# Output products of six delta heads as steps of the last two segments, with the final stage inside the heads' engine functions

## The diff under test

`project_out` is gone. Its delta half is split by heads. The products of delta heads 0 to 5 (6 for each of 16 panels) become steps `W_part`, eight in segment 9 and eight in segment 10, accumulated in PSUM banks 1 and 2 and added by VectorE. The products of heads 6 and 7 (2 for each panel), the sums of squares and the norm stand at the end of the engine functions of `run_heads`, with no second block. The 16 panels of six heads are loaded into 16 places in buffers that the heads no longer need, each behind a half panel of the attention part; the last two heads' panels come in two loads. `ORDER` and `FIRST_ORDER`, which hold for all segments, are rearranged.

```diff
-def second_panels(R): ...
+EARLY_HEADS = 6
+LATE_ROWS = H - EARLY_HEADS
 ORDER = [
-    ("D_keys", 0), ("A_logits", 0), ("D_keys", 1), ("E_read", 0), ("A_bias", 0), ("D_gram", 0), ("E_state", 0), ("U_queries", 0), ("D_decay", 0),
-    ("O_part", 0), ("E_read", 1), ("D_gram", 1), ("O_part", 1), ("G_chunk", 0), ("D_product", 0), ("P_square", 0), ("D_decay", 1), ("N_turn", 0),
+    ("D_keys", 0), ("A_logits", 0), ("A_bias", 0), ("O_part", 0), ("D_keys", 1), ("D_gram", 0), ("E_read", 0), ("Z_silu", 0), ("D_decay", 0),
+    ("E_state", 0), ("U_queries", 0), ("D_gram", 1), ("D_product", 0), ("P_square", 0), ("D_decay", 1), ("G_chunk", 0), ("N_turn", 0), ("G_chunk", 1),
+    ("U_logits", 0), ("E_read", 1), ("D_gram", 2), ("U_bias", 0), ("D_product", 1), ("D_decay", 2), ("W_part", 0), ("G_chunk", 2), ("E_state", 1),
+    ("W_part", 1), ("N_turn", 1), ("E_read", 2), ("W_part", 2), ("E_state", 2), ("N_turn", 2), ("D_product", 2), ("O_part", 1), ("E_read", 3),
...
-BEHIND = {"R": -1, "N": -1, "D": 0, "A": -1, "U": 0, "F": 1, "E": 2, "P": 3, "O": H, "V": -1, "G": -1, "Z": 1}
+BEHIND = {"R": -1, "N": -1, "D": 0, "A": -1, "U": 0, "F": 1, "E": 2, "P": 3, "O": H, "V": -1, "G": -1, "Z": 1, "W": H + 1}
...
 # SyncE
-                first_halves(2, KT)
+                first_halves(2, 4)
+                for n in range(4):
+                    load_delta_panel(n)
+                for n in range(4, KT):
+                    first_halves(n, n + 1)
+                    load_delta_panel(n)
                 wait(sp, step_done, H - 1, len(SOLVES))
-                wait(sp, ds_done, H - 3, TILES)
-                for n, place in enumerate(second_panels(R)):
-                    sp.dma_start(place, io["w_out"][n, :, ROWS_TILES:, :]).then_inc(panel_loaded[len(panel) + n], 16)
+                for i, place in enumerate(last_panel):
+                    half_n = slice(i * KT // 2, (i + 1) * KT // 2)
+                    sp.dma_start(place, io["w_out"][half_n, :, KT - LATE_ROWS:, :].rearrange("n p k c -> p n k c")).then_inc(panel_loaded[len(panel) + KT // 2 + i], 16)
...
 # TensorE
+                def delta_part(h, k):
+                    n = h * KT // 2 + k
+                    if n == 0:
+                        read_out(pe, "P_out", EARLY_HEADS - 1, 0)
+                        wait(pe, step_ready, H - 1, len(SOLVES))
+                    pe.wait_ge(panel_loaded[len(panel) + n // 2], 32)
+                    if n >= 2:
+                        pe.wait_ge(delta_added, n - 1)
+                    for i in range(EARLY_HEADS):
+                        last = pe.matmul(big[:, DELTA_BANKS[n % 2], 0:OWN], delta_panel[n][:, i, :], mix[:, ROWS_TILES + i, :], start=i == 0, stop=i == EARLY_HEADS - 1)
+                    last.then_inc(delta_done, 1)
...
+                read_out(pe, "P_out", H - 1, 0)
+                pe.wait_ge(part_added, KT)
+                for n in range(KT):
+                    half_n, at = divmod(n, KT // 2)
+                    if at == 0:
+                        pe.wait_ge(panel_loaded[len(panel) + KT // 2 + half_n], 16)
+                    if n >= 4:
+                        pe.wait_ge(added, n - 3)
+                    for k in range(LATE_ROWS):
+                        last = pe.matmul(big[:, OUT_BANKS[n % 4], 0:OWN], last_panel[half_n][:, at, k, :], mix[:, KT - LATE_ROWS + k, :], start=k == 0, stop=k == LATE_ROWS - 1)
+                    last.then_inc(block_done, 1)
+                    if n >= 2:
+                        sum_squares(n - 2)
...
-        project_out(nc, io, R, C, mix, panel_loaded, sem)
```

More of the change, by code:

```diff
@@ L962, in first_panels, with delta_panels, last_panels @@
     return [R[n][i][:, 0:ROWS_TILES * P].rearrange("p (k c) -> p k c", k=ROWS_TILES) for n, i in (("yv", 0), ("yv", 1), ("yk", 0), ("yk", 1))]
[L965 to L969, removed]
+EARLY_HEADS = 6
+LATE_ROWS = H - EARLY_HEADS
+LATE_AT = [("ground", n * EARLY_HEADS * P) for n in range(4)] + [("region", REGION_AT[-1] - (4 - n) * EARLY_HEADS * P) for n in range(4)] + [
+    ("region", PLACES["gw2"][1]), ("ground", PLACES["za"][1]), ("PT", 0), ("constants", C_ALIBI), ("ground", PLACES["A0"][1]), ("region", PLACES["yk2"][1]),
+    ("ground", PLACES["decays"][1]), ("ground", PLACES["decays"][1] + EARLY_HEADS * P)]
+assert len(LATE_AT) == KT
+def delta_panels(S, C, PT):
+    spaces = {"ground": S["ground"], "region": S["region"], "constants": C, "PT": PT[:, :, :].rearrange("p t c -> p (t c)")}
+    return [spaces[s][:, at:at + EARLY_HEADS * P].rearrange("p (k c) -> p k c", k=EARLY_HEADS) for s, at in LATE_AT]
+def last_panels(S):
+    size = KT // 2 * LATE_ROWS * P
+    return [S["ground"][:, at:at + size].rearrange("p (n k c) -> p n k c", n=KT // 2, k=LATE_ROWS) for at in (PLACES["B40"][1], PLACES["TU"][1])]
 QUADS = [(0, 4), (4, 8)]
@@ L990 @@
 ORDER = [
-    ("D_keys", 0), ("A_logits", 0), ("D_keys", 1), ("E_read", 0), ("A_bias", 0), ("D_gram", 0), ("E_state", 0), ("U_queries", 0), ("D_decay", 0),
-    ("O_part", 0), ("E_read", 1), ("D_gram", 1), ("O_part", 1), ("G_chunk", 0), ("D_product", 0), ("P_square", 0), ("D_decay", 1), ("N_turn", 0),
-    ("E_state", 1), ("G_chunk", 1), ("U_logits", 0), ("D_gram", 2), ("U_bias", 0), ("D_product", 1), ("Z_silu", 0), ("O_part", 2), ("G_chunk", 2),
-    ("D_decay", 2), ("E_read", 2), ("D_product", 2), ("O_part", 3), ("N_turn", 1), ("N_turn", 2), ("U_exp", 0), ("E_state", 2), ("O_part", 4),
@@ L995 @@
[L995 to L1002, removed]
@@ L1003 @@
-    ("G_chunk", 13), ("O_part", 7), ("G_chunk", 14), ("G_chunk", 15), ("G_out", 3),
+    ("D_keys", 0), ("A_logits", 0), ("A_bias", 0), ("O_part", 0), ("D_keys", 1), ("D_gram", 0), ("E_read", 0), ("Z_silu", 0), ("D_decay", 0),
+    ("E_state", 0), ("U_queries", 0), ("D_gram", 1), ("D_product", 0), ("P_square", 0), ("D_decay", 1), ("G_chunk", 0), ("N_turn", 0), ("G_chunk", 1),
+    ("U_logits", 0), ("E_read", 1), ("D_gram", 2), ("U_bias", 0), ("D_product", 1), ("D_decay", 2), ("W_part", 0), ("G_chunk", 2), ("E_state", 1),
@@ new lines @@
+    ("W_part", 1), ("N_turn", 1), ("E_read", 2), ("W_part", 2), ("E_state", 2), ("N_turn", 2), ("D_product", 2), ("O_part", 1), ("E_read", 3),
+    ("A_logits", 1), ("P_square", 1), ("O_part", 2), ("E_state", 3), ("U_exp", 0), ("A_bias", 1), ("P_norms", 0), ("O_part", 3), ("F_first", 0),
+    ("G_chunk", 3), ("E_read", 4), ("F_first", 1), ("N_turn", 3), ("W_part", 3), ("D_mask", 0), ("A_max", 0), ("E_state", 4), ("D_mask", 1),
+    ("F_w4", 0), ("W_part", 4), ("P_scale", 0), ("N_turn", 4), ("G_out", 0), ("E_read", 5), ("W_part", 5), ("F_w4", 1), ("E_state", 5), ("W_part", 6),
@@ new lines @@
+    ("F_z4", 0), ("G_chunk", 4), ("G_chunk", 5), ("G_chunk", 6), ("R_rows", 0), ("E_read", 6), ("A_exp", 0), ("G_chunk", 7), ("U_turn_p", 0),
+    ("F_z4", 1), ("G_out", 1), ("N_squares", 0), ("G_chunk", 8), ("G_chunk", 9), ("O_part", 4), ("A_turn_p", 0), ("E_state", 6), ("F_x5", 0),
+    ("P_out", 0), ("F_x5", 1), ("U_values", 0), ("W_part", 7), ("U_scale", 0), ("E_read", 7), ("N_norms", 0), ("O_part", 5), ("F_z5", 0),
+    ("G_chunk", 10), ("A_turn_p", 1), ("E_state", 7), ("F_z5", 1), ("F_x6", 0), ("O_part", 6), ("E_read", 8), ("A_values", 0), ("O_part", 7),
@@ L1004 @@
+    ("G_chunk", 11), ("G_out", 2), ("N_gates", 0), ("G_chunk", 12), ("D_inverse", 0), ("G_chunk", 13), ("F_x6", 1), ("A_scale", 0), ("G_chunk", 14),
+    ("F_z6", 0), ("E_state", 8), ("U_turn_o", 0), ("F_z6", 1), ("F_solve", 0), ("A_turn_o", 0), ("G_chunk", 15), ("D_mask", 2), ("D_mask", 3),
+    ("F_solve", 1), ("G_out", 3), ("F_solve", 2),
 ]
 FIRST_ORDER = [
-    ("V_turn", 0), ("G_chunk", 0), ("N_turn", 0), ("A_logits", 0), ("N_turn", 1), ("A_bias", 0), ("G_chunk", 1), ("G_chunk", 2), ("V_turn", 1),
@@ L1007 @@
[L1007 to L1010, removed]
-]
@@ L1012 @@
-BEHIND = {"R": -1, "N": -1, "D": 0, "A": -1, "U": 0, "F": 1, "E": 2, "P": 3, "O": H, "V": -1, "G": -1, "Z": 1}
-HEADS = {"U": (UNIT_HEAD,), "O": range(2), "V": (0,), "G": range(2), "Z": (0,)}
+    ("V_turn", 0), ("G_chunk", 0), ("A_logits", 0), ("A_bias", 0), ("V_turn", 1), ("G_chunk", 1), ("N_turn", 0), ("R_rows", 0), ("G_chunk", 2),
+    ("N_turn", 1), ("A_logits", 1), ("G_chunk", 3), ("A_bias", 1), ("V_turn", 2), ("G_out", 0), ("A_max", 0), ("A_exp", 0), ("N_turn", 2),
+    ("G_chunk", 4), ("V_turn", 3), ("G_chunk", 5), ("A_turn_p", 0), ("G_chunk", 6), ("N_turn", 3), ("G_chunk", 7), ("G_out", 1), ("G_chunk", 8),
@@ new lines @@
+    ("A_turn_p", 1), ("G_chunk", 9), ("G_chunk", 10), ("V_turn", 4), ("G_chunk", 11), ("N_turn", 4), ("N_squares", 0), ("G_out", 2), ("G_chunk", 12),
+    ("A_values", 0), ("G_chunk", 13), ("A_scale", 0), ("A_turn_o", 0), ("N_norms", 0), ("G_chunk", 14), ("N_gates", 0), ("G_chunk", 15), ("G_out", 3),
+]
+BEHIND = {"R": -1, "N": -1, "D": 0, "A": -1, "U": 0, "F": 1, "E": 2, "P": 3, "O": H, "V": -1, "G": -1, "Z": 1, "W": H + 1}
+HEADS = {"U": (UNIT_HEAD,), "O": range(2), "V": (0,), "G": range(2), "Z": (0,), "W": range(2)}
@@ L1178, in run_heads @@
```

(103 more changed lines are left out.)

## What the kernel has to compute

```python
o_a = _dsa_attention(...) * jax.nn.silu(z_a)             # 8 heads x 128
q_b, k_b, v_b = split(silu(causal_conv(qkv_b)))
o_b, s_new = _gated_delta(q_b, k_b, v_b, g, beta, delta_state, 64)
# inside, for each chunk, in order:
#   v_new = u_n - w_n @ s
#   o     = qg_n @ s + qk_n @ v_new
#   s     = s * exp(gl_n) + kd_n.T @ v_new
o_b = _rmsnorm(o_b, gnorm_w) * jax.nn.silu(z_b)          # 8 heads x 128
y = x + jnp.concatenate([o_a, o_b], axis=-1) @ w_out     # 2048 x 2048
y = _rmsnorm(y, final_norm_w)
```

## The kernel as it stood

| | |
|---|---|
| time, median of 3 (range) | 1104.79 us (1103.96 to 1109.64) |
| profiled execution, its time | 1102.38 us |
| its span, slowest core (all eight: 1084.3 to 1100.6) | 1100.6 us |
| TensorE matmul busy | 1025.1 us, 93% |
| VectorE, ScalarE, GpSimd busy | 47%, 27%, 29% |
| mean DMA rate | 118 GB/s |

### Its profile

How to read it: one execution, slowest core, us unless ns; L and a number is a source line. 1 busy time by engine, 2 the same in 40 slices (tenths; PEclk the granted TensorE clock), 3 DMA queues, 4 the chain that set the end, 5 groups by cost and what they waited for, 6 DMA issues and landing times. The chain is left out here.

```text
span 1100.6 us, 18860 instructions; the slowest of 8 cores (1084.3 to 1100.6 us)
## 1 busy us (share of the span) xinstructions
PE 1025.1 (93%) x7494; PEld 960.7 (87%) x7503; DVE 517.8 (47%) x1052; ACT 298.8 (27%) x707; POOL 315.9 (29%) x453
## 2 busy tenths in 40 slices
PE   4899999999999999999999998997999999889887
PEld 4689999788799999999999998896788888779787
DVE  3750000345355676788433433234576666534212
ACT  5710000223320111111113211445544555311011
POOL 3521111111111111111221110345677666630012
PEclk9989999999999999999999999998999999999899
DMA  7636545223244445443333368663112212143761
GB/s 197 210 98 170 132 117 136 64 83 107 84 115 132 132 121 137 112 111 100 102 99 100 99 181 236 201 174 94 34 49 72 73 34 76 34 143 96 224 217 43
DMA packets 84139, 130.41 MB, mean 118 GB/s; under 512 B 28476, under 2 KB 38980, under 8 KB 83924
## 3 DMA queue, kind: packets, MB, share of 16 engines
q1 hardware_dynamic: 77060, 115.95, 38.1%
q10 hardware_dynamic: 6992, 13.25, 3.3%
HBM read 112.40 MB, written 16.76 MB: 117 GB/s over the span
## 5 line engine op out<-in xcount | busy, mean ns | idle before, releaser
L550 PE MATMUL bank<-hH,wL 128*128 128x344 f32 (+1 forms) x960 | 315.0, 328 | 5.1 <-DVE region L684 2.8
L551 PE MATMUL bank<-hL,wH 128*128 128x344 f32 (+1 forms) x960 | 309.2, 322 | 0.0
L552 PE MATMUL bank<-hH,wH 128*128 128x344 f32 (+1 forms) x960 | 307.4, 320 | 0.0
L385 POOL TENSOR_TENSOR wL<-region,wH 128x512 fp32r<-128x512 f32 x84 | 112.4, 1339 | 501.8 <-ACT wH L407 501.8
L550 PEld LDWEIGHTS bank<-hH,wL 128*128 128x128 f32 x960 | 181.4, 189 | 5.8 <-POOL wL L385 3.5
L551 PEld LDWEIGHTS bank<-hL,wH 128*128 128x128 f32 x960 | 181.2, 189 | 0.1
L552 PEld LDWEIGHTS bank<-hH,wH 128*128 128x128 f32 x960 | 180.8, 188 | 0.0
L407 ACT ACTIVATE wH<-region 128x512 fp32r<-128x512 f32 x84 | 52.7, 628 | 381.2 <-PE bank L552 229.2
L572 PEld LDWEIGHTS bank<-own,region 128*128 128x128 f32 x1024 | 133.1, 190 | 7.9 <-issue 7.1
L572 PE MATMUL bank<-own,region 128*128 128x144 f32 (+1 forms) x1024 | 139.8, 288 | 0.0
L684 DVE TENSOR_TENSOR region<-bank,inv_rms 128x344 f32<-128x344 f32 (+1 forms) x47 | 23.7, 518 | 133.2 <-PE bank L552 131.8
(11 more groups left out here) (283 smaller groups left out, 1607.7 us busy)
## 6 DMA issues: line engine op xcount, KB each, us to landing
region<-in_w_in SPq DMA_DIRECT2D x228, 256.0 KB, 4.2
ground<-in_w_out SPq DMA_DIRECT2D x20, 512.0 KB, 8.5
wide_scratch<-region ACTq DMA_DIRECT2D x16, 521.5 KB, 5.5
region<-in_x_T SPq DMA_DIRECT2D x16, 520.0 KB, 5.7
region<-in_w_out SPq DMA_DIRECT2D x10, 512.0 KB, 5.5
ground<-sums_scratch SPq DMA_DIRECT2D x8, 576.0 KB, 4.0
region<-wide_scratch SPq DMA_DIRECT2D x8, 521.5 KB, 4.3
ground<-wide_scratch SPq DMA_DIRECT2D x8, 521.5 KB, 4.1
```

The lines of the kernel that those rows point to most:

```text
L385: pool.tensor_tensor(wL[m % PARTS][:, :, :], raw[slot(wide_pieces[m])][:, :, :], wH[m % PARTS][:, :, :].bitcast(F32), ALU.subtract).then_i ...
L550: pe.matmul(o, low[:, k, :], hH[:, kk, a:b], start=first, stop=False)
L551: pe.matmul(o, high[:, k, :], hL[:, kk, a:b], start=False, stop=False)
L552: last = pe.matmul(o, high[:, k, :], hH[:, kk, a:b], start=False, stop=end)
```

## A guess before measuring

The prediction took TensorE, together with the serial walk of the last delta head, to bound the changed stretch. From 1104.8 us it took off 13 for the end and 2 for segment 8, giving 1090 us, range 1080 to 1099.

## On the chip

Run time went down by 1.4%.

| | before (5 executions) | changed (3 executions) |
|---|---|---|
| time, median (range) | 1105.70 us (1103.96 to 1109.64) | 1092.15 us (1090.01 to 1092.31) |
| ratio, 95% interval | 1 | 0.9862 (0.9815 to 0.9909) |
| span of the slowest core, profiled run | 1100.6 us | 1090.2 us |
| matmul busy on it | 1025.1 us, 93% | 1022.5 us, 94% |

A forecast was written before the change was run, and what follows sets the result against it.

The forecast's parts named there:

- 13 of 16 us of idle and slow time: From the first attention part of segment 9 to the end: 13 of about 16 us not spent on products come back.
- The count behind the forecast: From the first attention part of segment 9 to the end: about 230 products at 0.245 us need 56 us, against about 72 taken.
- the 3 us kept back for waits on VectorE and the loads: Part of the 16 us at the end not expected back; VectorE (0.3 us a panel) and the loads should keep up.
- The 0.79 us of a slow step of the walk: Slow stretch after idle time in the last head's walk: two products were said to take 0.79 us.
- the pace of the first three panels: Start of the output stage before the change: the first three panels took 7.56 us where 6.6 was called the pace.
- The 3.83 us in which the engines meet: Idle time before the last stage, counted among the 16 us and put down to the engines meeting.
- In segment 8 the wait for a panel should mostly go, as the parts come later, but some gaps are now bare; 2 us net: Segment 8: the 4.30 us panel wait and slow part behind it (3.90 us for 2.13) mostly go; 2 us net gain.
- I count nothing for the new order in segments 0 to 7: Segments 0 to 7, TensorE busy 37.0 of 40 us: the rearranged step order was given no gain or loss.
- The 6 us either way: Margin allowed for the new step order in segments 0 to 7, as gain or loss.
- the feared end on the other side (18 us lost in these segments): Segments 0 to 7: TensorE idles 5.3 us in 40, not 3.0; 18 us lost, about 1108 us; slower by over 0.5%: 0.05.

## Review

### Why the prediction was right, and where two of its steps were not

The change made the kernel 1.4% faster, ratio 0.9862 (0.9815 to 0.9909), 1105.7 to 1092.2 us. The forecast was 1090 us, so its direction, its size and its main reason held. It counted nothing for the new order in segments 0 to 7, where about 2 us were lost, and it put idle time down to the meeting of the engines that was mostly a wait for two stores.

**The main cause is that products of the output stage now fill TensorE's idle time in the serial walk of the last delta head and behind it.** Taken out of there and run behind the heads, with all else as changed, the same products made the end (from segment 9 on) 75.05 us long in place of 65.10: 9.95 us. Of these about 5.7 are gaps of the walk, 2.9 the wait for the last head's output, and 1.3 a part that ran slow after gaps, with a granted clock of 0.58 over it.

**The forecast that 13 of 16 us of idle and slow time would come back: right, and a little low.** From the first attention part of segment 9 to the end the median core took 79.5 us before and 64.9 with the change, 14.6 us less. The count behind the forecast (230 products at 0.245 us) left no room for idle time, and there was hardly any: TensorE ran from 1028.4 to 1082.1 us without a gap, at full granted clock. All eight cores took the same time to 0.1 us. Of the 3 us kept back for waits on VectorE and the loads, about 1.4 were needed. Two readings on the way to the 16 us were off. The 0.79 us of a slow step of the walk were those of one product and not of two, as each leaves two records. And the pace of the first three panels, which have no sum of squares among them, is 6.12 us and not 6.6, so their slowness cost 1.4 us of the 7.56. The 16 us, which are 72 less 56, do not hang on either.

**"The 3.83 us in which the engines meet": nearly the right amount under the wrong name.** A meeting put back into the changed kernel at the same place cost 1.04 us. In the kernel before, the synchronising engine waited there for two state stores issued about 3 us before the other engines were done, and with it everyone. The change moves this wait to the very end of the program. With only that wait moved, the kernel before took 1100.3 us, ratio 0.9939 (0.9909 to 0.9969). Its idle time at the meeting fell from 3.83 to 0.72 us, and the end, from the last solve of segment 8 on, from 81.9 to 77.7, since the products behind the meeting no longer started slow either. So 4.2 us of the gain go with no longer waiting for the stores. Between these 77.7 us and the 75.05 of the changed kernel without filling lie 2.7 us. Of them 2.2 are no gain: the old order has one more attention part and a product of the walk behind that solve. The other 0.5 holds the meeting itself and what else differs between the two programs; it wasn't split further.

**"In segment 8 the wait for a panel should mostly go, as the parts come later, but some gaps are now bare; 2 us net": right in size.** Counted with all eight of its attention parts in both kernels, segment 8 went from 44.1 to 41.5 us in the median core, 2.6 less; the kernel before with only the wait for the stores moved, which is the same up to here, took 42.6, so 1.1 to 2.6 us is what the traces bear out. The wait fell from 4.0 to 1.6 us in the mean of the cores. On the slowest core of the changed kernel it was still 3.08 us, and the two parts behind took 2.9 us more than the pace (4.21 and 2.91 us against 2.13). What was left of the wait came from the order of the synchronising engine's own program: the load stands behind a wait for the last solve of segment 7. Issued one wait earlier, the panel cost nothing, and from last solve to last solve segment 8 took 38.7 us in place of 41.4.

**"I count nothing for the new order in segments 0 to 7": this step failed, by about 2 us.** Segments -1 to 7 took 288.8 us against 286.9. The wait for the block inverses rose from 2.9 us in the mean of the cores to 6.4, and it was 6.4 to 7.4 in every kernel with the new order and 2.9 to 4.0 in every one without. With the old order put back there the kernel took 1093.4 us, no faster than the change. So the longer wait is shown, and its cost in the kernel's time is not. The 6 us either way that the forecast allowed covered it, and the feared end on the other side (18 us lost in these segments) did not come near.

The terms as measured: 14.6 + 2.6 - 1.9 = 15.3 us in the heads of the median core, and 13.6 us in the kernel's time, whose slowest core is another one in each execution (1100.6 to 1090.2 us in the two profiled ones). The stage ahead of the heads hardly differed, 684.6 and 683.5 us in the median core.

### What to carry to other kernels

- A serial chain of small products with another engine between them is the place for independent products. Count what the engine loses there from start to start (0.93 us bare, 0.22 filled), not from the idle column (0.44). The Trainium skill, Perfetto Trace Analysis, section Optimization Strategy, says that interleaving stretches of a kernel with different limits may help; here the stretch limited by the walk took the products of the one limited by TensorE, and 9.95 us of the gain hang on it.
- When engines meet, look at what each of them waited for last. Here it was a store that nobody needed yet, 3.1 of 3.83 us, and moving one wait to the end gave 4.2 us without any rearrangement.
- A load that lands late may have been free to go for long. With one load issued a wait earlier, a segment took 38.7 us in place of 41.4. Look for the wait that stands ahead of it in the issuing engine's program, and not only at where its reader stands.

### What the runs showed of the hardware that I had not expected

- A meeting of all engines between two blocks costs 1.04 us when nothing is waited for in it.
- TensorE's idle time understates what a gap costs: 0.44 us in the row, 0.71 us in the stream.
- The end took 65.1 us on each of the eight cores once no gap was left, to 0.1 us, although panels were still being loaded (205 GB/s from 1025 to 1055 us on core 1). But filling is not what took the spread away: with the gaps bare again the same stretch took 75.0 to 75.1 us. In the kernel before it varied from 77.8 to 85.3 us. The wait for the stores was one source of that (1.70 to 5.78 us of idle time), and the granted clock behind it another: the first 48 records of the last stage took 6.12 us on one core and 7.5 to 8.9 on the seven others, on core 6 at a granted clock of 0.80 from 1055.7 to 1063.1 us.
- After gaps the granted clock can fall, although TensorE was busy more than half of the time. From 1030 to 1040 us of the kernel before it had 6.91 us of 10 busy, and the row reads:

```profile
1030.00:1040.00 10.00, 6.91 (x34) 5.26 (x33) 3.42 (x12) 0.00 (x0) 0.00 (x0) 0.74 0.91 234
```

The clock is 0.74, a mean over stretches at 1.2 and at 2.4 GHz. A gap can so be paid twice, the second time by full work that follows it. It isn't always: with the products taken out of the walk, a second row of bare gaps went by at a clock of 1.00 (4.23 of 6 us busy). What decides between the two was not tested.
